# Second feed-forward product of two layers: seven products of quarters in place of eight

## The chip, the core and the metric

The kernel runs on one core of a Trainium2 chip. The number that counts is the device time of one execution in microseconds; the median of several runs is reported. TensorE (PE in the profile) multiplies 128x128 tiles and accumulates in PSUM banks of 128 partitions by 512 float32 columns. VectorE (DVE), ScalarE (ACT) and GpSimd (POOL) work elementwise, and SyncE (SP) issues most of the transfers. Everything here is float32, and each float32 matmul shows as two matmul records and two weight-load records in the trace, so that counts of records are twice the counts of matmuls.

## The reference, cut to what matters

The whole computation is two blocks one after the other. The first block has two layers over 256 tokens of width 1024; each ends in a feed-forward part. The second block (attention, a recurrent mixer, product-key experts) starts from the x that the second layer leaves.

```python
D_MODEL, SEQ, DEPTH, D_FF = 1024, 256, 2, 4 * 1024

def hybrid_layer(x, ...):
    ...                                        # three mixers, gates, x = x + (...) @ w_out
    h = rms_norm(x, g_ffn)
    x = x + jnp.square(jax.nn.relu(h @ w_ff1)) @ w_ff2
    return x
```

What the change touches is the last product, `square(relu(...)) @ w_ff2`: 256 x 4096 by 4096 x 1024, once in each of the two layers.

## The kernel before

**Weights.** SP streams them in items of 4096 columns (2 MB) into a ring of three slots. `ff1_0` to `ff1_7` are 512 output columns each of the first product; `ff2_0` to `ff2_7` are 512 rows each of the second (all 1024 output columns). The first matmul of an item raises `weights.used`, and SP issues the load of item n when item n-2 has begun (line 500, `sp.wait_ge(weights.used, l * N1 + n + 2)`). Behind the last item of layer 1 SP's queue holds two tables of the second block, `con2` and `vec2` (lines 505 and 506, semaphore `const2_landed`), and then the second block's items `mod0` to `mod3`, the input `ctx` (which waits for `layer_done` of layer 1), `q0` and so on.

**First product.** TensorE fills one bank per 256 columns of hidden units; ScalarE takes its ReLU into `fT` (line 981) and VectorE squares it there (line 1284), in 16 steps i, with `ff_ready` behind each.

**Second product.** `fT[:, 4i+k, tile]` is the stationary operand, 128 tokens of tile t = 0 or 1, and 512 columns of a weight row block move. An item is 4 row chunks k, 2 token tiles and 2 column halves, so 16 matmuls of 512 columns. Four banks of `dve_ring` collect the four (tile, half) results over all 8 items. In the last item the order is by banks: (tile 0, half 0), (0, 1), (1, 0), (1, 1), and each bank is handed over when its four matmuls are done. In layer 0 the 8 transposes of the next layer's normed tile 0 (`normed_transposes`, line 539) stand ahead of the last bank's four matmuls.

**Tail of a layer.** VectorE's `tile_norm(l, 2, t, add_fed)` handles one token tile: for each half it adds the bank to x (line 1287) and sums squares (line 1012), then adds the two sums (1014), waits for ScalarE's square root (829), takes the reciprocal (1017), scales into `xn` (1019) and raises `xn_ready`. TensorE's transposes of that tile wait for `xn_ready`; ScalarE then copies tile 0 to `hT` (line 823) and VectorE tile 1 (line 1025), and the next layer's first product `cq` starts: 5 of its 8 matmuls of tile 0, the transposes of tile 1, the rest. After layer 1 the transposes are missing: TensorE goes on with `modulation` of the second block (mod0 to mod3, 8 matmuls each, into `dve_ring` banks), which needs `cond_ready` from GpSimd.

**The rings.** A `PsumRing` hands out four banks in turn. `open` waits until the bank opened four places earlier is free, `take` waits until it is full; both count, so banks must be freed in order. `act_ring` is banks 0 to 3 and `dve_ring` banks 4 to 7.

**GpSimd.** In this stretch it only issues two small loads, and in layer 1, when ScalarE has made `csig` (which waits for `const2_landed`), runs six small operations (lines 1306 to 1314) that end in `cond_ready`.

## Time and profile before

| what | us |
|---|---|
| median of 3 runs (2702.01 to 2710.18) | 2702.71 |
| the profiled execution | 2702.44 |
| its span, first to last instruction | 2700.6 |
| mean granted TensorE clock over the span | 0.977 of full speed |
| PE busy | 2476.3 (92% of the span) |
| DVE busy | 1289.1 (48%) |
| ACT busy | 560.9 (21%) |
| POOL busy | 542.6 (20%) |

Times in the trace are counted from the start of the span. In a timeline row the first number is the start, the second the length from the start of the first to the end of the last instruction merged into the row, then come engine, line, operation, what it writes and reads, and the number of records; brackets tell the idle time of that engine before it, and what ended it. The two second products run from 434 to 545 us and from 963 to 1073 us.

### The profile page before, as it was taken

To read this page: it belongs to the slowest core of one execution; us is meant where nothing else is said; L and a number is where in the kernel's file an instruction comes from. 1 tells how busy PE (TensorE), PEld (TensorE's weight loads), DVE (VectorE), ACT (ScalarE), POOL (GpSimd) and SP (SyncE) were. 2 spreads that over 40 slices of the span, in tenths; PEclk is the share of its full clock that TensorE was granted. 3 is DMA by queue.
4 is the path that set the end of the run, shared out by engine and by line. 5 is a ranking of instruction groups with operands and counts; after the bars stand their busy time and mean duration, and the time that the engine had idled before them with its cause. 6 is when DMAs were issued, how large, how long until landed. Compare 5 with 4: busy or idle time off the path is not lost.

```text
span 2700.6 us, 43865 instructions
## 1 busy us (share of the span) xinstructions
PE 2476.3 (92%) x18244; PEld 1679.0 (62%) x18244; DVE 1289.1 (48%) x2870; ACT 560.9 (21%) x1299; POOL 542.6 (20%) x434
## 2 busy tenths in 40 slices
PE   8999999999999999998899888999998988777787
PEld 6688786476886854444677777888865533332333
DVE  1873310037732101146538444555138677777765
ACT  1243000012430000114333233221002111111111
POOL 0000000000000000000011665640004464454542
PEclk9999999999999999999999999999999988899989
DMA  5333344334233444523453011002439999999997
GB/s 183 151 126 118 131 156 156 134 149 156 101 128 146 156 156 168 221 94 121 159 184 98 17 33 34 18 34 103 156 140 350 420 413 421 421 421 421 421 422 317
DMA packets 91227, 523.70 MB, mean 194 GB/s; under 512 B 39728, under 2 KB 39728, under 8 KB 43440
## 3 DMA queue, kind: packets, MB, share of 16 engines
q0 software_dynamic: 39360, 277.51, 25.2%
q1 hardware_dynamic: 51696, 243.80, 24.2%
q8 instruction: 120, 1.97, 0.3%
q14 instruction: 51, 0.42, 0.0%
HBM read 511.85 MB, written 9.44 MB: 193 GB/s over the span
## 4 chain that ended last, share of the span: by engine, by line
PE 67%; DVE 13%; DMA 10%; issue 4%; DVEq 2%; POOL 2%; ACT 1%; POOLq 1%; ACTq 0%; SPq 0%
PE psum L523 35%; PE psum L1598 23%; DMA mem<-weights,mem 10%; PE psum L2052 4%; DVE mem L2895 4%; DVE mem L2411 3%; PE psum L765 2%; PE psum L539 1%; PE psum L2024 1%; POOL mem L2945 1%; DVE mem L2694 1%; DVEq L2532 1%; POOL mem L3045 1%; POOLq L3002 0%; PE psum L1608 0%
## 5 line engine op out<-in xcount | busy, mean ns | idle before, releaser
L523 PE MATMUL psum<-mem 128*128 128x256 f32 (+10 forms) x4248 | 954.6, 397 | 7.5 <-DVE mem L1079 3.3
L1598 PE MATMUL psum<-mem 64*64 64x64 f32 (+6 forms) x12220 | 882.3, 268 | 59.2 <-DVEq L2698 14.5
L523 PEld LDWEIGHTS psum<-mem 128*128 128x128 f32 (+5 forms) x4248 | 692.1, 182 | 262.5 <-issue 168.2
L1598 PEld LDWEIGHTS psum<-mem 64*64 64x64 f32 (+3 forms) x12220 | 683.3, 150 | 257.4 <-issue 161.6
L2052 PE MATMUL psum<-mem 128*128 128x512 f32 x1024 | 495.4, 641 | 125.4 <-ACT mem L2375 125.3
L2052 PEld LDWEIGHTS psum<-mem 128*128 128x128 f32 x1024 | 205.0, 205 | 409.6 <-issue 240.1
L3045 POOL DMA_INDIRECT mem<-weights,mem x256 | 317.4, 1240 | 524.4 <-PE psum L2052 267.4
L2895 DVE CUSTOM_DVE_ANT_0 mem<-mem 128x1024 f32<-128x1024 f32 x256 | 307.6, 1225 | 139.3 <-DMA mem<-weights,mem 132.6
L2945 POOL TENSOR_TENSOR mem<-mem 128x512 f32<-128x512 f32 (+3 forms) x148 | 205.6, 1402 | 151.2 <-DVEq L2663 116.5
L2411 DVE TENSOR_TENSOR mem<-psum,mem 128x512 f32<-128x512 f32 (+1 forms) x145 | 97.3, 680 | 228.4 <-PE psum L1598 200.2
L2411 DVE TENSOR_TENSOR mem<-mem 128x512 f32<-128x512 f32 (+7 forms) x204 | 127.0, 631 | 88.9 <-ACTq L2160 67.5
L2370 ACT ACTIVATE mem<-mem 128x4 f32<-128x4 f32 (+2 forms) x70 | 14.4, 205 | 513.3 <-DVE mem L2899 513.3
L1284 DVE TENSOR_TENSOR mem<-mem 128x512 f32<-128x512 f32 x32 | 22.2, 692 | 193.7 <-ACTq L982 193.7
L1071 DVE SCALAR_TENSOR_TENSOR mem<-mem 128x256 f32<-128x256 f32 x240 | 105.6, 481 | 9.4 <-issue 0.9
L1304 POOL DMA_DIRECT2D mem<-vectors x1 | 0.5, 537 | 540.5 <-DVEq L1291 540.5
L1287 DVE TENSOR_TENSOR mem<-psum,mem 128x512 f32<-128x512 f32 x8 | 5.5, 691 | 205.5 <-PE psum L523 205.5
L1306 POOL MEMSET mem<- 128x256 f32 x1 | 0.3, 311 | 494.1 <-ACT mem L985 494.1
L3008 POOL DMA_DIRECT2D rates_dram<-mem x16 | 14.2, 892 | 402.4 <-DVEq L2581 402.4
L2375 ACT ACTIVATE mem<-mem 128x128 f32<-128x128 f32 x256 | 82.5, 390 | 32.6 <-DVE mem L2411 30.8
L2292 ACT ACTIVATE mem<-psum 128x512 f32<-128x512 f32 x80 | 47.7, 597 | 132.7 <-PE psum L1598 132.7
L837 ACT ACTIVATE mem<-psum 128x512 f32<-128x512 f32 (+4 forms) x88 | 45.6, 569 | 104.4 <-PE psum L523 100.2
L981 ACT ACTIVATE mem<-psum 128x512 f32<-128x512 f32 x32 | 19.1, 597 | 201.5 <-PE psum L523 201.5
(245 smaller groups left out, 1330.1 us busy)
## 6 DMA issues: line engine op xcount, KB each, us to landing
mem<-weights SPq DMA_DIRECT2D x100, 2048.0 KB, 7.4
rates_dram<-mem POOLq DMA_DIRECT2D x16, 512.0 KB, 5.0
mem<-rates_dram SPq DMA_DIRECT2D x32, 256.0 KB, 4.6
mem<-weights SPq DMA_DIRECT2D x7, 1024.0 KB, 6.8
mem<-weights SPq DMA_DIRECT2D x2, 2176.0 KB, 8.4
mem<-weights,mem POOLq DMA_INDIRECT x256, 26.3
mem<-weights SPq DMA_DIRECT2D x2, 1536.0 KB, 8.1
mem<-weights SPq DMA_DIRECT2D x2, 1152.0 KB, 8.7
```

The lines of the kernel that those rows point to most:

```text
L523: ins = pe.matmul(out, lhsT, rhs, start=start, stop=stop, skip_group_check=skip)
L765: ins = pe.matmul(b, mg[:, k, t * P:(t + 1) * P], w[half][:, k, :], start=k == 0, stop=k == 7)
L837: return A(dst, src(b) if src else b, func).then_inc(act_ring.free, 1)
L1071: v.scalar_tensor_tensor(cacc[:, c, :], src, w, cacc[:, c, :], ALU.mult, ALU.add)
L1598: ins = pe.matmul(out, lhsT, rhs, start=start, stop=stop, skip_group_check=skip)
L2052: last = pe.matmul(psum[:, 4 + 2 * t + half, :], diag[:, n % DIAGS, :], rows_uv[buf_of[n]][:, D + half * 512:D + (half + 1) * 512], start= ...
L2292: A((Dm if j < LEVELS - 1 else DTm)[:, d * 512:(d + 1) * 512], banks[d], ACT.Copy)
L2375: A(diag[:, n % DIAGS, :], ident, ACT.Copy, scale=g1[:, n:n + 1]).then_inc(diag_ready.sem, 1)
L2411: return v.tensor_tensor(o, a, b, op)
L2895: v.tensor_tensor_reduce(u, u, h2[:, t, :], 1.0, 0.0, ALU.mult, ALU.add, actp[:, n:n + 1])
L2945: return pool.tensor_tensor(o, a, b, op)
L3045: pool.indirect_dma_start(out=rows_uv[buf_of[n]], out_offset=None, in_=UV, in_offset=bass.IndirectOffsetOnAxis(ap=eidx_u[:, n:n + 1], axis ...
```

## The change

Each item's product is computed by the seven products of Winograd's form of Strassen's scheme. The item is a 256 x 512 block of `fT` times a 512 x 1024 block of weights. It is cut in quarters: a11, a12 are token tile 0 with the first and the last two row chunks, a21, a22 are tile 1; b11, b12, b21, b22 are the weights by first or last two row chunks and by column half. GpSimd forms four sums of token quarters (each 128 x 256), VectorE four sums of weight quarters (each 128 x 1024), both in two buffers used in turn. TensorE does seven products of two matmuls each, P1 and P2 from plain quarters, then, behind a wait for both kinds of sums, P6, P5, P3, P7, P4. Seven banks collect them over the eight items: P1, P2, P3 in `act_ring`, the others in `dve_ring`. The results are combined once, in the tail of the layer: C11 = P1+P2, C12 = P1+P6+P5+P3, C21 = P1+P6+P7+P4, C22 = P1+P6+P5+P7; ScalarE copies P1 to memory for that.

```diff
+    def quarters(i):
+        f, s = fT[:, 4 * i:4 * i + 2, :], fT[:, 4 * i + 2:4 * i + 4, :]
+        return f[:, :, 0:P], s[:, :, 0:P], f[:, :, P:T], s[:, :, P:T]
+    def weight_quarters(i):
+        w = km_view(weights.view(ITEM[f"ff2_{i}"], 4096), D)
+        return w[:, 0:2, 0:512], w[:, 0:2, 512:D], w[:, 2:4, 0:512], w[:, 2:4, 512:D]
@@ TensorE
-            banks = []
+            names = ("P1", "P2", "P6", "P5", "P3", "P7", "P4")
+            banks = [open_(act_ring, l, "ff2")] + [open_(act_ring, l, "held") for _ in range(2)]
+            banks = dict(zip(("P1", "P2", "P3", "P6", "P5", "P7", "P4"), banks + [open_(dve_ring, l, "ff2") for _ in range(4)]))
+            def product(name, i):
+                ...
+                tokens, w = {"P1": (a11, b11), "P2": (a12, b21), "P3": (s4, b22), "P4": (a22, t4),
+                             "P5": (s1, t1), "P6": (s2, t2), "P7": (s3, t3)}[name]
+                for j in range(2):
+                    last = mm(banks[name], tokens[:, j, :], w[:, j, :], i + j == 0, i == 7 and j == 1)
             for i in range(8):
-                w = km_view(item(l, f"ff2_{i}"), D)
+                item(l, f"ff2_{i}")
                 pe.wait_ge(*ff_ready.at(l, 2 * i + 1))
-                for k, t, half in by_banks if i == 7 else by_rows:
-                    if (i, t, half, k) == (7, 1, 1, 0) and l + 1 < LAYERS:
-                        normed_transposes(l + 1, 0, 0)
-                    ...
+                product("P1", i)
+                product("P2", i)
+                pe.wait_ge(*token_sums_ready.at(l, i))
+                pe.wait_ge(*weight_sums_ready.at(l, i))
+                for name in names[2:]:
+                    if (name, i) == ("P4", 7) and l + 1 < LAYERS:
+                        normed_transposes(l + 1, 0, 0)
+                    product(name, i)
@@ ScalarE
+            A(first_product, act_ring.take(act, "ff2"), ACT.Copy)
+            act.drain().then_inc(first_product_copied.sem, 1)
@@ VectorE
+        def weight_sums(l, i):
+            v.wait_ge(*item_landed(l, f"ff2_{i}"))
+            if i >= 2:
+                v.wait_ge(*item_begun(l, f"ff2_{i - 1}"))
+            ...
+            v.tensor_tensor(t1, b12, b11, ALU.subtract)
+            v.tensor_tensor(t3, b22, b12, ALU.subtract)
+            v.drain()
+            v.tensor_tensor(t2, b22, t1, ALU.subtract)
+            v.drain()
+            v.tensor_tensor(t4, b21, t2, ALU.subtract)
+            v.drain().then_inc(weight_sums_ready.sem, 1)
@@ VectorE, squares
                 v.tensor_tensor(f, f, f, ALU.mult).then_inc(ff_ready.sem, 1)
+                if i == 13:
+                    weight_sums(l, 0)
+            for i in range(1, 8):
+                weight_sums(l, i)
@@ VectorE, tail (add_first, add_second, add_fourth, add_third; tile 1 now takes half 1 first)
+            def add_first(xs):
+                v.wait_ge(*first_product_copied.at(l))
+                v.tensor_tensor(xs, act_ring.peek(v, "layers", "ff2", l), xs, ALU.add).then_inc(act_ring.free, 1)
+                v.drain()
+                v.tensor_tensor(xs, act_ring.peek(v, "layers", "held", 2 * l), xs, ALU.add).then_inc(act_ring.free, 1)
+            def add_second(xs):
+                v.tensor_tensor(first_product, dve_ring.take(v, "ff2"), first_product, ALU.add).then_inc(dve_ring.free, 1)
+                fifth = dve_ring.take(v, "ff2")
+                v.tensor_tensor(xs, fifth, xs, ALU.add)
+                v.tensor_tensor(x[:, 1, 512:D], fifth, x[:, 1, 512:D], ALU.add).then_inc(dve_ring.free, 1)
+                v.drain()
+                v.tensor_tensor(xs, xs, first_product, ALU.add)
+                v.drain()
+                v.tensor_tensor(xs, act_ring.peek(v, "layers", "held", 2 * l + 1), xs, ALU.add).then_inc(act_ring.free, 1)
+            def add_fourth(xs):
+                v.tensor_tensor(first_product, dve_ring.take(v, "ff2"), first_product, ALU.add).then_inc(dve_ring.free, 1)
+                v.drain()
+                v.tensor_tensor(xs, xs, first_product, ALU.add)
+            def add_third(xs):
+                v.tensor_tensor(xs, xs, first_product, ALU.add)
+                v.drain()
                 v.tensor_tensor(xs, dve_ring.take(v, "ff2"), xs, ALU.add).then_inc(dve_ring.free, 1)
@@ GpSimd
+        def token_sums(l, i):
+            pool.wait_ge(*ff_ready.at(l, 2 * i + 1))
+            if i >= 2:
+                pool.wait_ge(*item_begun(l, f"ff2_{i - 1}"))
+            ...                                # s1, s3, drain, s2, drain, s4, drain
+        for i in range(8):
+            token_sums(0, i)
         pool.wait_ge(*layer_done.at(0))
         pool.dma_start(vec, V1[1]).then_inc(vec_landed, 16)
+        for i in range(6):
+            token_sums(1, i)
         pool.wait_ge(*cond_sig_ready.at(0))
         ...
         pool.drain().then_inc(cond_ready.sem, 1)
+        for i in range(6, 8):
+            token_sums(1, i)
```

`ACT_LAYERS` goes from 180 to 184: `act_ring` has six more banks in the two layers, and its two padding banks at the end of layer 1 are gone.

On TensorE, the end of layer 0's second product, items `ff2_6` and `ff2_7`, up to the transposes of tile 1 (L523 and L539 are `mm` and `transposes`). Before:

```order
L523 MATMUL psum<-mem 128x512 [waits ff_ready,weights_landed1]
L523 MATMUL psum<-mem 128x512 x15
L523 MATMUL psum<-mem 128x512 [waits ff_ready,weights_landed2]
L523 MATMUL psum<-mem 128x512 x11
L539 MATMUL psum<-mem 128x128 [waits act_bank_free,xn_ready]
L539 MATMUL psum<-mem 128x128 x3
L539 MATMUL psum<-mem 128x128 [waits act_bank_free]
L539 MATMUL psum<-mem 128x128 x3
L523 MATMUL psum<-mem 128x512 x4
L523 MATMUL psum<-mem 128x384 [waits act_bank_free,weights_landed0,hT_by_act]
L523 MATMUL psum<-mem 128x384 x4
L539 MATMUL psum<-mem 128x128 [waits dve_bank_free,xn_ready]
```

And of the change, from the second wait of `ff2_6` on (L544 is `mm`, L560 `transposes`):

```order
L544 MATMUL psum<-mem 128x512 [waits weight_sums_ready,token_sums_ready]
L544 MATMUL psum<-mem 128x512 x9
L544 MATMUL psum<-mem 128x512 [waits ff_ready,weights_landed2]
L544 MATMUL psum<-mem 128x512 x3
L544 MATMUL psum<-mem 128x512 [waits weight_sums_ready,token_sums_ready]
L544 MATMUL psum<-mem 128x512 x7
L560 MATMUL psum<-mem 128x128 [waits act_bank_free,xn_ready]
L560 MATMUL psum<-mem 128x128 x3
L560 MATMUL psum<-mem 128x128 [waits act_bank_free]
L560 MATMUL psum<-mem 128x128 x3
L544 MATMUL psum<-mem 128x512 x2
L544 MATMUL psum<-mem 128x384 [waits act_bank_free,weights_landed0,hT_by_act]
```

An item has 14 matmuls in place of 16, with a new wait after the fourth. Between the matmuls that complete tile 0 (P3) and the transposes of tile 0 stand two matmuls (P7) in place of four, and behind these transposes two (P4) in place of four.

On GpSimd, the part of layer 1 from its fifth group of token sums to its last. Before, the rows from line 1306 on were the only ones:

```order
L1306 MEMSET mem 128x256 [waits cond_sig_ready]
L1307 ISA
L1307 TENSOR_TENSOR mem<-mem 128x2
L1309 TENSOR_TENSOR mem<-mem 128x8x2
L1310 TENSOR_TENSOR mem<-mem 128x2
L1312 TENSOR_TENSOR mem<-mem 128x2
L1314 COPY mem<-mem 128x128
```

And of the change:

```order
L1392 TENSOR_TENSOR mem<-mem 128x256
L1402 MEMSET mem 128x256 [waits cond_sig_ready]
L1403 TENSOR_TENSOR mem<-mem 128x2
L1405 TENSOR_TENSOR mem<-mem 128x8x2
L1406 TENSOR_TENSOR mem<-mem 128x2
L1408 TENSOR_TENSOR mem<-mem 128x2
L1410 COPY mem<-mem 128x128
L1387 TENSOR_TENSOR mem<-mem 128x256 [waits weights_used,ff_ready]
L1388 TENSOR_TENSOR mem<-mem 128x256
L1390 TENSOR_TENSOR mem<-mem 128x256
L1392 TENSOR_TENSOR mem<-mem 128x256
```

The wait for `cond_sig_ready` and the six operations behind it stand ahead of the token sums of items 6 and 7 of layer 1.

On VectorE, the tail of a layer, from the last add of tile 0 to the last add of tile 1. Before (L1012 is the sum of squares, L1019 the scaling into `xn`):

```order
L1287 TENSOR_TENSOR mem<-psum,mem 128x512 [waits dve_bank_full]
L1012 ISA mem<-mem 128x512
L1012 ISA mem 128x1
L1014 TENSOR_TENSOR mem<-mem 128x1
L1017 RECIPROCAL mem<-mem 128x1 [waits root_ready]
L1019 TENSOR_SCALAR mem<-mem 128x1024
L1287 TENSOR_TENSOR mem<-psum,mem 128x512 [waits dve_bank_full]
L1012 ISA mem<-mem 128x512
L1012 ISA mem 128x1
L1287 TENSOR_TENSOR mem<-psum,mem 128x512 [waits dve_bank_full]
```

And of the change (L1048 is the sum of squares, L1055 the scaling; L1354 adds P3, L1357 P7 and L1364 P4):

```order
L1354 TENSOR_TENSOR mem<-psum,mem 128x512 [waits act_bank_full]
L1048 ISA mem<-mem 128x512
L1048 ISA mem 128x1
L1050 TENSOR_TENSOR mem<-mem 128x1
L1053 RECIPROCAL mem<-mem 128x1 [waits root_ready]
L1055 TENSOR_SCALAR mem<-mem 128x1024
L1357 TENSOR_TENSOR mem<-psum,mem 128x512 [waits dve_bank_full]
L1359 TENSOR_TENSOR mem<-mem 128x512
L1048 ISA mem<-mem 128x512
L1048 ISA mem 128x1
L1362 TENSOR_TENSOR mem<-mem 128x512
L1364 TENSOR_TENSOR mem<-psum,mem 128x512 [waits dve_bank_full]
```

In a whole tail eleven adds of 512 columns stand where four stood, seven for tile 0 and the common sums, and four behind tile 0's `xn`, where two were.

## Rows read from the trace of the kernel before

**Rows 1.** The page: busy us of each engine (share of the span) xinstructions

```profile
PE 2476.3 (92%) x18244; PEld 1679.0 (62%) x18244; DVE 1289.1 (48%) x2870; ACT 560.9 (21%) x1299; POOL 542.6 (20%) x434
```

**Rows 2.** Windows inside the second products: busy us (records), clock, DMA share, GB/s

```profile
core 0: us, PE busy (x) PEld busy (x) DVE busy (x) ACT busy (x) POOL busy (x), PEclk, DMA share, GB/s
460.00:500.00 40.00, 40.00 (x94) 17.68 (x94) 0.00 (x0) 0.00 (x0) 0.00 (x0) 1.00 0.42 158
1000.00:1040.00 40.00, 40.00 (x94) 17.68 (x93) 0.00 (x0) 0.00 (x0) 0.00 (x0) 1.00 0.44 166
```

**Rows 3.** Timeline: last ReLU of layer 0, then VectorE's whole tail of that layer

```profile
434.26 0.60 ACT L981 ACTIVATE mem<-psum 128x512 f32<-128x512 f32 x1 [6.31 <-PE psum L523]
...
533.83 0.69 DVE L1287 TENSOR_TENSOR mem<-psum,mem 128x512 f32<-128x512 f32 x1 [98.21 <-PE psum L523]
534.66 0.69 DVE L1012 CUSTOM_DVE_ANT_0 mem<-mem 128x512 f32<-128x512 f32 x1
...
537.26 0.69 DVE L1287 TENSOR_TENSOR mem<-psum,mem 128x512 f32<-128x512 f32 x1 [1.91 <-PE psum L523]
...
539.66 0.76 DVE L1019 TENSOR_SCALAR mem<-mem 128x1024 f32<-128x1024 f32 x1
540.70 0.69 DVE L1287 TENSOR_TENSOR mem<-psum,mem 128x512 f32<-128x512 f32 x1 [0.28 <-PE psum L523]
...
545.06 0.69 DVE L1287 TENSOR_TENSOR mem<-psum,mem 128x512 f32<-128x512 f32 x1 [2.85 <-PE psum L523]
```

**Rows 4.** Timeline of PE and ACT around the two groups of transposes, layer 0

```profile
540.50 1.09 PE L539 MATMUL psum<-mem 128*128 128x128 f32 x8
...
548.29 1.09 PE L539 MATMUL psum<-mem 128*128 128x128 f32 x8
...
541.25 2.17 ACT L823 ACTIVATE mem<-psum,mem 128x128 f32<-128x128 f32 x8 [1.87 <-PE psum L539]
```

**Rows 5.** Timeline: SP's last loads of layer 1, then csig and GpSimd's work behind it

```profile
1032.53 0.33 SPq L501 DMA_DIRECT2D mem<-weights  x1
...
1043.00 0.22 ACT L985 ACTIVATE mem<-mem 128x16 f32<-128x16 f32 x1 [78.01 <-DMA mem<-vectors]
...
1043.28 0.31 POOL L1306 MEMSET mem<- 128x256 f32 x1 [494.11 <-ACT mem L985]
...
1045.13 0.29 POOL L1314 COPY mem<-mem 128x128 f32<-128x128 f32 x1
```

**Rows 6.** GpSimd adds and VectorE beside them: groups (mean ns), and timeline

```profile
L2945 POOL TENSOR_TENSOR mem<-mem 128x256 f32<-128x256 f32 x1 | 0.7, 676 | 18.7 <-DVEq L2623 18.7
...
L2945 POOL TENSOR_TENSOR mem<-mem 128x256 f32<-128x256 f32 x2 | 2.2, 1127 | 0.0
...
L2411 DVE TENSOR_TENSOR mem<-mem 128x1024 f32<-128x1024 f32 x18 | 22.1, 1226 | 69.0 <-ACTq L2160 67.5
```

**Rows 7.** Timeline: end of layer 1 and start of the second block

```profile
1062.58 0.69 DVE L1287 TENSOR_TENSOR mem<-psum,mem 128x512 f32<-128x512 f32 x1 [98.21 <-PE psum L523]
...
1073.44 3.64 PE L1598 MATMUL psum<-mem 128*32 128x512 f32 x32 [0.59 <-issue]
1078.11 1.95 PE L1598 MATMUL psum<-mem 128*128 128x2 f32 x16 [1.03 <-DVEq L2486]
1083.23 3.64 PE L1598 MATMUL psum<-mem 128*32 128x512 f32 x16 [3.18 <-DMA mem<-weights]
1088.17 1.93 PE L1598 MATMUL psum<-mem 128*32 128x512 f32 x16 [1.30 <-DMA mem<-weights]
```

**Rows 8.** Windows around pauses of TensorE, columns as in Rows 2

```profile
292.00:293.00 1.00, 0.00 (x0) 0.00 (x0) 0.91 (x3) 0.00 (x0) 0.00 (x0) 1.00 0.00 0
...
1080.00:1081.00 1.00, 0.05 (x1) 0.00 (x0) 0.17 (x1) 0.00 (x0) 0.00 (x0) 0.86 0.94 393
...
1084.00:1085.00 1.00, 1.00 (x12) 0.26 (x8) 0.00 (x0) 0.00 (x0) 0.00 (x0) 0.50 0.99 426
1087.00:1088.00 1.00, 0.00 (x0) 0.00 (x0) 0.63 (x1) 0.00 (x0) 0.00 (x0) 0.73 0.96 397
```

More of the change, by code:

```diff
@@ L46, in sections @@
     return out
-ACT_LAYERS = 180
+ACT_LAYERS = 184
 SECTIONS_ACT = sections(("layers", 1, ACT_LAYERS), ("attention", 1, 152))
@@ L488, in build_program, with item_landed, item_begun @@
     w1_off, _ = offsets(ITEMS1)
+    def item_landed(l, name):
+        n = ITEM[name]
+        loads = sum(1 for m in range(n % SLOTS, N1, SLOTS) if ITEMS1[m][1])
+        return weights.landed[n % SLOTS], (l * loads + weights.loads_before(n)) * 16
+    def item_begun(l, name):
+        return weights.used, SLOTS + l * N1 + ITEM[name] + 1
+    def quarters(i):
[4 more added lines that the diff above has]
+        return w[:, 0:2, 0:512], w[:, 0:2, 512:D], w[:, 2:4, 0:512], w[:, 2:4, 512:D]
     def layers_sp(sp):
@@ L791, in layers_pe @@
             for i in range(8):
-                w = km_view(item(l, f"ff2_{i}"), D)
+                item(l, f"ff2_{i}")
                 pe.wait_ge(*ff_ready.at(l, 2 * i + 1))
-                by_rows = [(k, t, half) for k in range(4) for t in range(TT) for half in range(2)]
-                by_banks = [(k, t, half) for t in range(TT) for half in range(2) for k in range(4)]
-                for k, t, half in by_banks if i == 7 else by_rows:
-                    if (i, t, half, k) == (7, 1, 1, 0) and l + 1 < LAYERS:
-                        normed_transposes(l + 1, 0, 0)
-                    if i == 0 and k == 0:
-                        banks.append(open_(dve_ring, l, "ff2"))
-                    last = mm(banks[2 * t + half], fT[:, 4 * i + k, t * P:(t + 1) * P],
-                              w[:, k, half * 512:(half + 1) * 512], i + k == 0, i == 7 and k == 3)
-                    if i == 7 and k == 3:
-                        last.then_inc(dve_ring.full, 1)
+                product("P1", i)
@@ L1003, in layers_v, with tile_norm @@
         v.drain()
-        def tile_norm(l, i, t, add=None):
-            for half in range(2):
+        def tile_norm(l, i, t, add=None, halves=(0, 1)):
+            for half in halves:
                 cols_ = slice(half * 512, (half + 1) * 512)
```

27 lines of the change are left out of this document (25 added, 2 removed).

## The prediction, made before the changed kernel ran

> **What bounds the kernel now.** I read the page's busy times first [rows 1], then the windows over the second products, then the timeline of each engine at their ends. TensorE is busy 92% of the span [rows 1], and inside the second products it is busy 100% at full clock while VectorE, ScalarE and GpSimd do nothing and the transfers take 0.42 to 0.44 of the DMA engines [rows 2]. So there a matmul less is time less, the new elementwise work finds idle engines, and what needs care is the two ends, where TensorE waits for VectorE's norms, and whatever else the idle engines have queued.
>
> **A matmul.** From the last ReLU of layer 0 to VectorE's first add of a finished bank are 533.83 - 434.26 = 99.57 us [rows 3]. Both follow the end of a bank, and between these ends lie seven items of 16 and 4 more matmuls, 116: 0.858 us each. An item takes 13.73 us now and 14 x 0.858 = 12.02 us with 14 matmuls. If nothing else moved, 32 matmuls fewer would give 27.5 us. The matmuls keep their shape. Accumulating in one bank twice running costs nothing new: the last item does it now, four in a row, at 3.43 us for four (533.83, 537.26, 540.70) [rows 3].
>
> **Sums, most items.** VectorE's four differences of 128x1024 cost 1.23 us each [rows 6], some 5.1 us with drains. GpSimd's four adds of 128x256 cost 0.68 to 1.13 us each [rows 6], 3 to 5 us. From item 2 on both start when the item before has begun (about one matmul, 1.0 us, into it: the load that follows the beginning of item 5, started at 1031.48 as worked out below, is issued at 1032.53 [rows 5]) and are wanted 3.43 us into their own item, so they have 12.02 + 3.43 - 1.0 = 14.4 us. They cost nothing. The first item's weight sums stand on VectorE between squares 13 and 14, which are 6.9 us apart (6.31 us of ScalarE's idle time and its 0.60 [rows 3]); 5.1 us fit. Without that cover each microsecond over 14.4 would be paid at every item. A load for item n has from the beginning of n-2 some 24 us; the traffic there fills 0.44 of the engines [rows 2], and 14% less time raises it to about 0.5.
>
> **Items 0 to 6 of layer 0:** 14 matmuls fewer, 12.0 us gained.
>
> **Item 7 and the tail of layer 0,** counted from the start of the item (now 533.83 - 3.43 - 0.20 = 530.20; 0.20 us is the lag between TensorE's going on, 540.50 [rows 4], and VectorE's add, 540.70 [rows 3]). Products end each 1.72 us. VectorE can take the fourth, P5, at 7.07. It adds it twice (second start 0.61 later, an estimate from 0.69 us adds that overlap slightly), then needs dependent steps of 0.83 us (533.83 to 534.66 [rows 3]): the common sum at 8.51, P3 at 9.34, though P3 was ready at 8.78. From that add to TensorE's transposes are 540.50 - 537.26 = 3.2 us [rows 3, 4]: they start at 12.54. TensorE has finished P7 at 10.30 and pauses 2.2 us, where now it pauses not at all. Then transposes (0.93) and P4 to 15.2; ScalarE needs until 12.54 + 0.75 + 2.17 + 0.1 = 15.5 [rows 4] for `hT`, so another 0.3 us. VectorE, in order behind tile 0, starts P7's add at 12.55, the next at 13.38, squares at 14.21, the add of half 0 at 14.91, P4's at 15.74, and the transposes of tile 1 follow 3.2 us later, at 18.95. Now they come at 548.29 - 530.20 = 18.09 [rows 4]. The item loses 0.9 us instead of gaining 1.7. Layer 0 gives 12.0 - 0.9 = 11.1 us.
>
> **Item 6 of layer 1.** In layer 1 GpSimd waits for `cond_sig_ready` ahead of its sums for item 6. Now item 7 starts at 1062.58 - 3.63 = 1058.95 [rows 7], item 5 two items earlier at 1031.48. The last load is issued at 1032.53, `con2` and `vec2` queue behind it, and `csig` comes at 1043.00 [rows 5], 11.5 us after item 5's start. All of this hangs on item 5's start, so it holds in the change. GpSimd's six operations run from 1043.28 to 1045.42 [rows 5], so its sums for item 6 can start 14.0 us after item 5's start. TensorE wants them at 12.02 + 3.43 = 15.45. At 0.68 us an add and 0.3 for drains they are ready at 17.0: a pause of 1.6 us. But VectorE's differences for item 7 start at 12.02 + 1.0, beside them. Beside VectorE operations of about 512 columns (0.69 us) GpSimd's add took 1.127 in place of 0.676 us [rows 6], 0.45 more; beside 1024 columns (1.23 us) I scale that to 0.80. Three of the four differences are left, so 4 x 0.68 + 3 x 0.80 + 0.3 = 5.4 us, ready at 19.4: a pause of **4.0 us**. I take this, since the rows show the two engines hindering each other. The upper bound is three whole differences waited out, 4 x 0.68 + 3 x 1.23 + 0.3 = 6.7, a pause of 5.2 us.
>
> The Trainium skill, SBUF — State Buffer, section Who interferes with whom, says that a VectorE instruction with two SBUF inputs contends with a GpSimd instruction that reads SBUF, through a shared port that one of them holds for its whole instruction. By that rule the pause is the upper bound and the time 1.2 us later than forecast. The trace agrees in kind, 1.127 beside 0.676 us [rows 6].
>
> **Item 7 of layer 1 and the second block.** TensorE ends P4 at 12.0 instead of 13.7. But mod0's bank in `dve_ring` is free only when VectorE has added P7 (12.55 + 0.69 = 13.25), mod1's when it has added P4 (16.4); now mod0 starts at 1073.44 - 1058.95 = 14.5 [rows 7] and mod1 at 16.3. mod2 waits for its load, which is issued when mod0 has begun and came 1083.23 - 1073.44 = 9.8 us behind it [rows 7]: 23.1 instead of 24.3, just behind the small matmuls that wait for VectorE's copies (now to 21.1, then to 23.0). mod3 too waits for its load. I take 1.2 us of gain, with 0 and 1.7 as ends. Layer 1 gives 12.0 - 4.0 + 1.2 = 9.2 us.
>
> **Sum.** 11.1 + 9.2 = 20.3 us. The profiled execution took 2702.44, 0.27 below the median of 2702.71, so the sum gives 2682.1 against it and **2682.3 us** against the median. What follows is released in turn by TensorE and moves along.
>
> **Rivals.**
> (a) *The sums of item 6 are in time.* Speaks for it: a GpSimd add at 0.68. Against: even then 1.6 us are missing. The constants would have to land 1.6 to 4.0 us sooner. Gain 24.3, time 2678.
> (b) *The clock falls in a new pause.* With TensorE idle 1.88 us the granted clock stayed at 1.00 (2.4 GHz); through 1077 to 1083, idle but for 1.95 us of two-column matmuls, it fell to 0.50 (1.2 GHz) at about 1080.8 and came back at about 1087.5 [rows 7, 8], 4.3 us after work resumed; the modulation's 16 records took 3.64 us there against 32 before. Work resumed for 4.3 us at half speed loses 2.2 us. The pause of 4.0 us is longer than any that kept the clock. One fall gives 2684.5, both pauses 2686.7.
> (c) *Slower: the sums pace every item.* If GpSimd's group took longer than 14.4 us, each item would stretch by the rest. At 16.1 us a group, or 3.9 us an add, the gain is gone; at 5 us an add a group takes 20.3, an item 12.0 + 5.9 = 17.9 us against 13.7 now, and 14 such items make the kernel some 59 us longer, 2762. The costliest 128x256 add in the trace is 1.13 us [rows 6].
> (d) *It doesn't save what it says:* waits in mid-item or the other operand buffers slow the matmul stream. 0.3 us at each of 16 waits would give 2687, a record of 0.49 us instead of 0.43 the whole gain. The start of an item carries two waits now at no visible cost [rows 2].
>
> **How the numbers follow.** The forecast, with pauses of 1.6 to 5.2 us, spans 2679.5 to 2684 and gets 0.58; (a) 0.12; (b) 0.18; (c) 0.02; (d) 0.10, of which 0.06 at 2684 to 2690 and 0.04 with most of the gain lost. The range from 2677 to 2688 takes in the first three and part of (d). A measurement of this kernel can tell about 0.3%, 8.1 us, from no change. Faster by more: 0.94; within: 0.04; slower by more: 0.02.
>
> **What would show it.** TensorE's stream in the second products at 0.429 us a record with no pause in items 0 to 5 of either layer; in layer 1 one pause of about 4 us fifteen microseconds after item 5's start, ended by GpSimd; in layer 0 a pause of about 2.2 us ahead of the transposes of tile 0, ended by VectorE; GpSimd's adds longer beside VectorE's differences; `xn` of tile 1 19 us after item 7's start; mod1 waiting for VectorE. Wrong it would be with pauses at every item, with none at item 6 of layer 1, or with half clock in the second products.

## The result, and the profile after

The changed kernel took 2688.86 us in the median of 5 runs (2684.01 to 2690.26), the kernel before 2708.38 in 5 runs beside them (2702.01 to 2711.72). The ratio is 0.9931, with a 95% interval from 0.9911 to 0.995: faster, by 13.5 to 24 us. The forecast was 2682.3 us with a range of 2677 to 2688. The sign and the size of the gain (20.3 forecast, 19.5 between these medians) came out, and the time itself lies 0.86 us above the range: of the 6.6 us by which it misses 2682.3, 5.7 are the base, which the forecast took at 2702.71.

The page of after, busy us of each engine as in [rows 1], and two windows inside the second products, as in [rows 2]:

```profile
PE 2461.6 (92%) x18180; PEld 1673.8 (62%) x18180; DVE 1389.5 (52%) x2948; ACT 562.1 (21%) x1301; POOL 625.6 (23%) x498
...
core 0: us, PE busy (x) PEld busy (x) DVE busy (x) ACT busy (x) POOL busy (x), PEclk, DMA share, GB/s
460.00:500.00 40.00, 40.00 (x95) 17.71 (x94) 21.78 (x15) 0.00 (x0) 22.90 (x15) 1.00 0.50 183
985.00:1025.00 40.00, 40.00 (x94) 17.67 (x93) 17.64 (x13) 0.00 (x0) 14.22 (x9) 1.00 0.50 193
```

TensorE still runs through at full clock, with as many records in 40 us as before, and VectorE (busy 0.54 and 0.44 of the two windows) and GpSimd (0.57 and 0.36) now work beside it. The traffic went from 0.42 to 0.50 of the DMA engines.

The end of layer 0's second product. First ScalarE's last ReLU, then VectorE's add of P3 and its add of P4, then TensorE (against [rows 3, 4]):

```profile
435.36 0.60 ACT L1014 ACTIVATE mem<-psum 128x512 f32<-128x512 f32 x1 [6.31 <-PE psum L544]
...
528.49 0.69 DVE L1354 TENSOR_TENSOR mem<-psum,mem 128x512 f32<-128x512 f32 x1
...
534.79 0.69 DVE L1364 TENSOR_TENSOR mem<-psum,mem 128x512 f32<-128x512 f32 x1
...
531.79 1.09 PE L560 MATMUL psum<-mem 128*128 128x128 f32 x8 [2.06 <-DVEq L1056]
532.73 1.88 PE L544 MATMUL psum<-mem 128*128 128x512 f32 x4
534.81 3.49 PE L544 MATMUL psum<-mem 128*128 128x384 f32 x10 [0.20 <-ACTq L858]
538.14 1.04 PE L560 MATMUL psum<-mem 128*128 128x128 f32 x8
```

From the last ReLU to the transposes of tile 1 are 538.14 - 435.36 = 102.78 us, before 548.29 - 434.26 = 114.03 [rows 3, 4]: 11.25 us less.

Layer 1, around the wait of item 6. GpSimd's first small operation behind the wait for the condition and its last; its sums for item 6, and the first of item 7; VectorE's differences for item 5 (first) and item 7 (all); TensorE:

```profile
1026.02 0.31 POOL L1402 MEMSET mem<- 128x256 f32 x1 [15.72 <-ACT mem L1018]
...
1027.48 0.29 POOL L1410 COPY mem<-mem 128x128 f32<-128x128 f32 x1
1028.00 1.42 POOL L1387 TENSOR_TENSOR mem<-mem 128x256 f32<-128x256 f32 x1 [0.24 <-issue]
1029.39 1.70 POOL L1388 TENSOR_TENSOR mem<-mem 128x256 f32<-128x256 f32 x1
1031.23 1.52 POOL L1390 TENSOR_TENSOR mem<-mem 128x256 f32<-128x256 f32 x1
1032.89 1.52 POOL L1392 TENSOR_TENSOR mem<-mem 128x256 f32<-128x256 f32 x1
1034.65 0.72 POOL L1387 TENSOR_TENSOR mem<-mem 128x256 f32<-128x256 f32 x1 [0.24 <-issue]
...
1015.50 1.23 DVE L1064 TENSOR_TENSOR mem<-mem 128x1024 f32<-128x1024 f32 x1 [5.79 <-PE psum L544]
...
1027.52 1.32 DVE L1064 TENSOR_TENSOR mem<-mem 128x1024 f32<-128x1024 f32 x1 [7.06 <-PE psum L544]
1028.76 1.74 DVE L1065 TENSOR_TENSOR mem<-mem 128x1024 f32<-128x1024 f32 x1
1030.58 1.59 DVE L1067 TENSOR_TENSOR mem<-mem 128x1024 f32<-128x1024 f32 x1
1032.24 1.59 DVE L1069 TENSOR_TENSOR mem<-mem 128x1024 f32<-128x1024 f32 x1
...
1034.51 22.56 PE L544 MATMUL psum<-mem 128*128 128x512 f32 x48 [4.53 <-POOLq L1393]
```

TensorE pauses 4.53 us, ended by GpSimd. Its 48 records behind the pause take 22.56 us, where 48 x 0.429 = 20.6. The clock tells why; windows, columns as in [rows 2]:

```profile
1034.00:1036.00 2.00, 1.49 (x3) 0.73 (x4) 0.00 (x0) 0.00 (x0) 1.76 (x3) 0.79 0.00 0
1036.00:1038.00 2.00, 2.00 (x3) 0.81 (x3) 0.00 (x0) 0.00 (x0) 1.50 (x3) 0.50 0.00 0
1038.00:1040.00 2.00, 2.00 (x5) 0.87 (x4) 0.00 (x0) 0.00 (x0) 0.00 (x0) 0.86 0.00 0
```

It falls to 0.50 (1.2 GHz) just behind the pause and is back by 1040. The start of the second block (against [rows 7]):

```profile
1058.21 1.93 PE L1696 MATMUL psum<-mem 128*32 128x512 f32 x16 [1.13 <-DVE mem L1357]
1061.18 1.92 PE L1696 MATMUL psum<-mem 128*32 128x512 f32 x16 [1.05 <-DVE mem L1364]
1065.57 6.89 PE L1696 MATMUL psum<-mem 128*128 128x2 f32 x32 [2.46 <-DVEq L2584]
1073.01 1.92 PE L1696 MATMUL psum<-mem 128*32 128x512 f32 x16 [0.55 <-DMA mem<-weights]
```

### The profile page after: what moved, and what is told of

Its sections match the earlier page's. It is cut to its first block, busy times and chain, and to the rows that moved or that the text cites. A ratio compares the mean times of both kernels' runs of the same rounds, so it can differ in the third digit from the quotient of the medians.

```text
span 2688.5 us, 44031 instructions
## 1 busy us (share of the span) xinstructions
PE 2461.6 (92%) x18180; PEld 1673.8 (62%) x18180; DVE 1389.5 (52%) x2948; ACT 562.1 (21%) x1301; POOL 625.6 (23%) x498
## 4 chain that ended last, share of the span: by engine, by line
PE 65%; DVE 13%; DMA 10%; issue 5%; POOL 2%; DVEq 2%; ACT 1%; POOLq 1%; ACTq 0%; SPq 0%
PE psum L544 33%; PE psum L1696 24%; DMA mem<-weights,mem 10%; PE psum L2150 4%; DVE mem L2993 4%; DVE mem L2509 3%; PE psum L786 2%; PE psum L560 1%; POOL mem L3143 1%; PE psum L2122 1%; POOL mem L3043 1%; DVE mem L2792 1%; POOLq L3100 0%; PE psum L1706 0%; DVEq L2630 0%
## 5 line engine op out<-in xcount | busy, mean ns | idle before, releaser
L544 PE MATMUL psum<-mem 128*128 128x256 f32 (+9 forms) x4184 | 928.8, 394 | 12.5 <-POOLq L1393 4.5
L544 PEld LDWEIGHTS psum<-mem 128*128 128x128 f32 (+5 forms) x4184 | 679.9, 181 | 253.8 <-issue 152.5
L2150 PE MATMUL psum<-mem 128*128 128x512 f32 x1024 | 495.8, 641 | 124.4 <-ACT mem L2473 123.4
L1387 POOL TENSOR_TENSOR mem<-mem 128x256 f32<-128x256 f32 x16 | 22.7, 1418 | 897.9 <-DVE mem L1334 672.8
L786 PE MATMUL psum<-mem 128*128 128x512 f32 x128 | 59.2, 623 | 3.8 <-DVEq L1323 3.8
L2792 DVE STREAM_TRANSPOSE mem<-mem 128x512 f32<-128x512 f32 x64 | 45.5, 711 | 27.2 <-ACTq L2391 23.4
```

Of the source, the lines that this page charges most:

```text
L544: ins = pe.matmul(out, lhsT, rhs, start=start, stop=stop, skip_group_check=skip)
L786: ins = pe.matmul(b, mg[:, k, t * P:(t + 1) * P], w[half][:, k, :], start=k == 0, stop=k == 7)
L2150: last = pe.matmul(psum[:, 4 + 2 * t + half, :], diag[:, n % DIAGS, :], rows_uv[buf_of[n]][:, D + half * 512:D + (half + 1) * 512], start= ...
L2792: v.transpose(DTm[:, d * 512:(d + 1) * 512], Dm[:, d * 512:(d + 1) * 512])
```

## The experiments

Two milestones divide each traced execution: the start of `q0`'s products (the first row of 128x512 records behind `mod3` and its transposes), up to which all of the change lies, and the end of the span.

| kernel | q0 starts, us | from there to the end, us | time of the traced execution, us |
|---|---|---|---|
| before, first trace | 1095.92 | 1604.7 | 2702.44 |
| before, second (e7) | 1096.54 | 1610.0 | 2708.31 |
| before, third (e12) | 1098.77 | 1609.3 | 2709.92 |
| after | 1080.76 | 1607.7 | 2690.26 |
| after again (e1) | 1083.96 | 1609.9 | 2695.67 |
| after again (e8) | 1082.19 | 1605.1 | 2689.14 |
| after again (e10) | 1080.60 | 1604.1 | 2686.46 |
| token sums first (e2) | 1073.43 | 1605.2 | 2680.38 |
| token sums first again (e9) | 1074.40 | 1608.2 | 2684.41 |
| differences wait (e3) | 1075.15 | 1603.9 | 2680.97 |
| P3 late (e4) | 1082.34 | 1608.9 | 2692.96 |
| tail in another order (e5) | 1074.35 | 1604.1 | 2680.23 |
| pauses filled (e6) | 1081.10 | 1600.7 | 2683.64 |
| sums first, one pause filled (e11) | 1073.52 | 1606.3 | 2681.61 |

**The changed kernel again.** No edit; three times, each beside other kernels on its chip.

> The changed kernel again, beside the kernel before on the same chip. Theory (the sum of the prediction holds and the miss came from the baseline, whose three runs shown read 2702.71 where five read 2708.38): before minus after is 20 us, with 3 more or less, whatever the two levels are, and two executions of the same kernel differ by how many stretches of half clock (1.2 GHz) they catch. Rival (the gain of the product is partly given back in the second block, where the profile of after was 3.0 us longer from the first q0 matmul to the end): before minus after is 12 to 16 us, and the stretch from the first q0 matmul to the end is again longer than 1604.7 us by 3 us.

> The changed kernel once more, beside which the two kernels that follow are read. The ratio to the kernel before should again lie between 0.989 and 0.994, with a pause of TensorE of 4.5 us ahead of item 6 of the second layer's second product, and a median of 2686 to 2690 us. My theory of the missed time: the kernel before has its centre at 2708 to 2710 us and the change takes 20 to 22 us from it.

> The changed kernel again, on one chip with the two kernels that follow. Ratio to the kernel before 0.990 to 0.994; the pause of 4.5 to 4.9 us ahead of item 6 of the second layer is there, and behind it the clock is at half for 1.4 to 3 us worth of records.

Medians 2687.40, 2685.45 and 2687.66 us, ratios 0.9907 (0.9894 to 0.992), 0.9915 (0.9902 to 0.9929) and 0.9923 (0.9909 to 0.9936). The pause at item 6 was 4.50, 4.86 and 4.43 us, and the clock fell behind it each time: the 48 records took 22.29, 23.91 and 22.56 us. The medians of before beside them are 22.8, 22.7 and 20.8 us higher, so the difference of about 20 us came again and the rival's 12 to 16 did not, though in the first of these traces the part behind q0 was longer again, by 5 us where the rival had 3. For the second I had expected a median of 2686 to 2690 and a pause of 4.5 us; it had 2685.45 and 4.86. There GpSimd's last operation ahead of the sums ran beside a VectorE difference and took 1.22 us in place of 0.29, so the sums began later:

```profile
1026.34 1.22 POOL L1410 COPY mem<-mem 128x128 f32<-128x128 f32 x1
```

**The queue order on GpSimd.** The sums of items 6 and 7 go ahead of the wait for the condition.

```diff
-        for i in range(6):
+        for i in range(8):
             token_sums(1, i)
         pool.wait_ge(*cond_sig_ready.at(0))
         ...
-        for i in range(6, 8):
-            token_sums(1, i)
```

> GpSimd's token sums of items 6 and 7 of layer 1 are moved ahead of its wait for cond_sig_ready. Theory: the pause of 4.53 us in item 6 of layer 1 goes, and with it the half clock behind it, which cost 1.9 us in the profile of after; cond_ready comes about 9 us into item 7's time but mod0 starts later still, so nothing takes its place: 4.5 to 6.5 us faster than e1_after, all eight items of layer 1 at 12.02 us. Rival (the new items are bound by the sums everywhere, or a later wait takes the pause over): less than 2 us.

> The changed kernel with the token sums of the second layer's last two items ahead of the wait for the next stage's condition, a second time. My theory (the queue order on GpSimd and nothing else makes the pause, and the fall of the clock goes with it): no pause in the second layer, q0 near 1073 us, 4.5 to 6.5 us less than the changed kernel beside it. Rival (the 5.6 us of the first time were in part chance of the clock later in the program): 3 us or less.

Medians 2681.81 us (ratio 0.9898, 0.9884 to 0.9913) and 2683.62 (0.9902, 0.9884 to 0.9919), 5.6 and 4.0 us less than the changed kernel beside them. TensorE's row in e2, and GpSimd's last operation for the condition, which now comes 7.6 us later:

```profile
1019.51 30.20 PE L544 MATMUL psum<-mem 128*128 128x512 f32 x70
1050.86 1.92 PE L1694 MATMUL psum<-mem 128*32 128x512 f32 x16 [1.14 <-DVE mem L1357]
...
1035.07 0.29 POOL L1410 COPY mem<-mem 128x128 f32<-128x128 f32 x1
```

The pause is gone and nothing takes its place: the condition is wanted at 1050, 15 us later. In the traces q0 starts 6.2 to 10.5 us before that of the changed kernel. It is the order of GpSimd's queue that makes the pause; what makes it as long as it is, the next experiment shows. The second measurement fell a little short of the 4.5 us that I had set as the lower end. Each pair of medians alone is near the noise (0.9898 and 0.9907 to the same runs of before, with intervals that overlap); over all nine runs against the twenty of the changed kernel the means are 4.7 us apart, with a 95% interval of about 1.8 to 7.5.

**The two engines kept apart.** GpSimd's queue as in the changed kernel, but VectorE's differences of item 7 wait for the sums of item 6.

```diff
         def weight_sums(l, i):
             ...
+            if (l, i) == (LAYERS - 1, 7):
+                v.wait_ge(*token_sums_ready.at(l, 6))
```

> VectorE's weight differences of item 7 of layer 1 wait until GpSimd's token sums of item 6 are done; the rest is the changed kernel. Theory (GpSimd's four adds, 1.42 to 1.70 us each beside VectorE's differences, take 0.72 us alone, as they do for item 7): they end about 3.0 us after their start, the pause in item 6 falls from 4.5 to about 1.7 us, and the kernel is 2.8 us faster than e1_after, up to 4.7 if the clock no longer falls behind the pause. Rival (the adds are slow for another reason, such as TensorE reading the same memory): they stay at 1.4 to 1.7 us and the pause stays at 4.5.

Median 2684.56 us (0.9909, 0.9894 to 0.9923), 2.8 us less than e1, which the medians can't tell from nothing (e1's ratio is 0.9907); the trace shows it. GpSimd's four adds for item 6 (first and last), the first for item 7 beside VectorE, then TensorE:

```profile
1027.85 0.72 POOL L1389 TENSOR_TENSOR mem<-mem 128x256 f32<-128x256 f32 x1 [0.24 <-issue]
...
1030.27 0.72 POOL L1394 TENSOR_TENSOR mem<-mem 128x256 f32<-128x256 f32 x1
1031.23 1.75 POOL L1389 TENSOR_TENSOR mem<-mem 128x256 f32<-128x256 f32 x1 [0.24 <-issue]
...
1031.10 20.87 PE L544 MATMUL psum<-mem 128*128 128x512 f32 x48 [1.30 <-POOLq L1395]
```

Alone an add takes 0.72 us, beside VectorE 1.42 to 1.75, though TensorE works beside most of the former and pauses beside most of the latter. So of the 4.53 us pause 1.3 are the late start and the rest is the two engines hindering each other. Behind 1.30 us of pause the clock stays, and the 48 records take 20.87 us.

**P3 late.** In the last item P7 before P3.

```diff
-                for name in names[2:]:
+                for name in names[2:] if i < 7 else ("P6", "P5", "P7", "P3", "P4"):
```

> The last item takes P7 ahead of P3 (P1, P2, P6, P5, P7, P3, P4), so tile 0 is complete one product later; the rest is the changed kernel. Theory (VectorE's chain from P3's add sets both groups of transposes): P3's add starts at 10.5 us after item 7's start in place of 9.2, the transposes of tile 0 in layer 0 at 13.7 in place of 12.5 and those of tile 1 at 20.1 in place of 18.9; in layer 1 mod0 and mod1 start 1.2 us later. 1 to 2.5 us slower than e1_after. Rival (TensorE's own work sets the end of the layer, the order does not matter): no difference over 0.5 us in either place.

Median 2692.91 us (0.9937, 0.9925 to 0.9949), 5.5 us more than e1, where 1 to 2.5 were expected. Layer 0 in e4: VectorE's add of P3, now ended by TensorE, and the two groups of transposes:

```profile
528.36 0.69 DVE L1354 TENSOR_TENSOR mem<-psum,mem 128x512 f32<-128x512 f32 x1 [1.36 <-PE psum L544]
...
531.66 1.97 PE L560 MATMUL psum<-mem 128*128 128x128 f32 x8 [3.34 <-DVEq L1056]
...
540.43 1.04 PE L560 MATMUL psum<-mem 128*128 128x128 f32 x8
```

The pause grew by 1.28 us, as expected, and the clock fell in it: the transposes of tile 1 come 8.77 us behind those of tile 0, 6.35 in after. In layer 1 `mod0` waits 2.42 us in place of 1.13. So P3 first in the last item is worth its place; the e1 it is compared with had a fall in layer 0 too, and I can't tell the 3 us left over from chance. The traces don't show them: q0 starts at 1082.34 us in e4 and at 1080.60 to 1083.96 in the four of the changed kernel.

**The tail in another order,** with the token sums first:

```diff
@@ add_second, behind P1+P6 (x11 and x12 are the halves of tile 1)
+                v.tensor_tensor(xs, first_product, xs, ALU.add)
+                v.tensor_tensor(x12, first_product, x12, ALU.add)
@@ tile_norm of tile 0, between the sum of squares and the wait for the root
+                v.tensor_tensor(x11, first_product, x11, ALU.add)
@@ add_fourth, all of it (add_third keeps only its last add)
+                seventh = dve_ring.take(v, "ff2")
+                v.tensor_tensor(xs, seventh, xs, ALU.add)
+                v.tensor_tensor(x11, seventh, x11, ALU.add).then_inc(dve_ring.free, 1)
@@ TensorE, layer 0
-                    if (name, i) == ("P4", 7) and l + 1 < LAYERS:
-                        normed_transposes(l + 1, 0, 0)
                     product(name, i)
+            if l + 1 < LAYERS:
+                normed_transposes(l + 1, 0, 0)
```

> The changed kernel with the token sums of the second layer's last two items issued ahead of the wait for the next stage's condition (so without the 4.5 us pause), and with the last item's sums on VectorE in another order: the first and the sixth product are added to the second token tile as they come, the seventh goes straight to where it belongs, and in the first layer the fourth product stands ahead of the transposes of the first token tile. My theory (the tail of the item is a chain of VectorE's adds behind the products): the third product's add starts 8.8 us after the item's start in place of 9.2, the second tile's transposes start 18.4 to 18.5 us after it in place of 18.9; in the second layer the first condition product comes at 13.6 us (13.3 before), the second at 15.4 us in place of 16.3, and what follows about 1 us earlier. In all about 1.3 us less than with the sums first alone, 6 to 8 us less than the changed kernel: 2679 to 2682 us. Rival: the tail is set by the copies of the transposed tiles and their products on TensorE, and then the order of the adds changes nothing, 5 to 6 us less than the changed kernel.

Median 2680.23 us (0.9901, 0.9885 to 0.9916), 5.2 us less than e8: no better than the token sums alone (0.9898 and 0.9902). Layer 1 in e5:

```profile
1052.28 3.64 PE L1701 MATMUL psum<-mem 128*32 128x512 f32 x32 [1.74 <-DVE mem L1368]
1058.11 6.99 PE L1701 MATMUL psum<-mem 128*128 128x2 f32 x32 [2.18 <-DVEq L2589]
...
1074.35 15.67 PE L1701 MATMUL psum<-mem 128*128 128x512 f32 x32 [2.22 <-DMA mem<-weights]
```

From the first add of item 7 to the small products (128x2) are now 17.17 us in place of 18.10 in e2 (1058.11 - 1040.94, 1058.21 - 1040.11), 0.93 less, as worked out. But q0 then waits 2.22 us for its load, where in e2 it waited 1.21 for VectorE, and starts 33.41 us behind that add (33.32 in e2). Layer 0 lost: P3's add came 0.34 us sooner and the add ahead of the root gave 0.6 back, and with P4 first TensorE waits 1.92 us for ScalarE's copies behind the transposes. The clock fell there too (10 records in 5.19 us in place of 3.49), and the transposes of tile 1 came 20.8 us behind the item's start, where 18.4 to 18.5 were expected and e2 has 20.1 with a fall. So the result is the rival's, nothing, though in layer 1 it is a load that takes the gain.

**The pauses filled.** Matmuls with unused results ahead of the two waits.

```diff
+                if (l, i) == (LAYERS - 1, 6):
+                    filler(i, 5)
                 pe.wait_ge(*token_sums_ready.at(l, i))
                 ...
                     if (name, i) == ("P4", 7) and l + 1 < LAYERS:
+                        filler(i, 2)
                         normed_transposes(l + 1, 0, 0)
```

> The changed kernel with matmuls added whose results are not used: five in the second layer's item 6 ahead of the pause in which TensorE waits for the token sums, and two in the first layer's last item ahead of the transposes of the first token tile. They keep TensorE busy in a part of these pauses and move nothing that the other engines wait for. My theory (the clock falls to half because of these pauses, and the price of a fall is 1.4 to 1.9 us each): the sums still end at the same time, item 6 goes on at the same time, but its 48 records then take 20.6 us in place of 22.3 to 22.6, and the time is 1.4 to 3 us below the changed kernel's, 2684 to 2687 us. Rival (the falls come by chance and not from these pauses, or the pause is the sums' alone): the clock falls as before and there is no difference, or 0.4 us more for each matmul that outlasts its pause.

Median 2684.39 us (0.9914, 0.99 to 0.9928), 1.1 us less than e8. TensorE in e6 at both places (L831 is the filler), and in the second block:

```profile
528.35 1.88 PE L831 MATMUL psum<-mem 128*128 128x512 f32 x4
530.57 1.09 PE L560 MATMUL psum<-mem 128*128 128x128 f32 x8 [0.34 <-DVEq L1065]
...
536.91 1.04 PE L560 MATMUL psum<-mem 128*128 128x128 f32 x8
...
1026.91 4.46 PE L831 MATMUL psum<-mem 128*128 128x512 f32 x10
1031.52 20.87 PE L544 MATMUL psum<-mem 128*128 128x512 f32 x48
...
1068.33 3.64 PE L1705 MATMUL psum<-mem 128*32 128x512 f32 x16 [2.48 <-DMA mem<-weights]
```

At both places the clock stays. In layer 0 this needs a comparison, as it stays in some unfilled traces too: here TensorE resumes at 530.57 us (531.24 in e11, below), and the unfilled traces that resumed at 530.53 to 531.39 all fell. From the transposes of tile 0 to those of tile 1 are 6.34 us (7.76 in e8, where it fell), and the 48 records take 20.87 us (23.91). That is 1.4 + 3.0 us. But of it 3.9 are gone by q0: from mod0 to q0 are 27.58 us, 23.64 in e8, since here the clock fell in the wait ahead of `mod3`, whose 16 records take 3.64 in place of 1.92 us: `mod3` begins 14.8 us behind mod0 in e6 and in after alike, and from there to q0 are 12.77 us in e6 and 7.75 in after. At item 6 the pause causes the fall: it comes with the pause in five traces of five, and not in e6, where the pause is filled, in e2, e5, e9 and e11, where there is none, or in e3, where it is 1.30 us. A fall that is avoided there can be paid at another pause.

**Both.** The token sums first, and `filler(i, 2)` in layer 0.

> The same as the one before, and in the first layer's last item two matmuls more, whose results are not used, in the 2.06 us in which TensorE waits for the first token tile's norm. My theory: the clock does not fall there; where it fell it cost 1.4 us, and it fell in about half of the executions traced so far, so 0.7 us less on the mean than the kernel before it in this list, at the edge of what can be told. Rival: no difference, or worse by up to 0.4 us if the added matmuls delay the transposes.

Median 2682.62 us (0.9904, 0.9887 to 0.992), 1.0 us less than e9. The transposes are 6.35 us apart, 7.77 in e9. The traces agree; the medians can't tell so little.

**The kernel before again.**

> The kernel before once more, for a second trace of it. My theory: the execution that I predicted from, with a span of 2700.7 us, is at the lower end of what this kernel takes, because it kept the full clock through pauses that other executions do not; the median here is 2706 to 2711 us, and the trace shows more stretches at half clock than the first one, among them one or both of those behind the 1.9 us pauses at 292 and 820 us. Both layers' second products run without a pause as before. Rival: the first trace is typical, the median is 2701 to 2704 us, and the change saves only 14 us.

> The kernel before a third time, for its trace. The two traced executions of it so far took 2702.4 and 2708.3 us (q0 of the second block started at 1095.9 and 1096.5 us), the four traced ones of the changed kernel 2686.5 to 2695.7 us (q0 at 1080.6 to 1084.0): 15 us apart, where the medians of all runs are 21 apart. If the traced ones of before were on the lucky side, this one takes 2708 to 2712 us, and the clock's falls that make it longer are seen in it, behind q0 or ahead of it. If they were not, it takes 2702 to 2707 us with q0 at 1096 us, and the 6 us stay open.

Medians 2706.48 us (2702.6 to 2712.0, 11 runs) and 2709.65 us (2704.87 to 2713.28, 10 runs). TensorE at `mod3`, then the windows behind it, in the second trace; then both in the third:

```profile
1086.55 3.64 PE L1598 MATMUL psum<-mem 128*32 128x512 f32 x16 [1.25 <-DMA mem<-weights]
...
1090.00:1100.00 10.00, 7.96 (x40) 5.42 (x37) 6.05 (x16) 2.23 (x5) 0.00 (x0) 0.67 0.99 421
...
1088.47 3.64 PE L1598 MATMUL psum<-mem 128*32 128x512 f32 x16 [1.26 <-DMA mem<-weights]
...
1090.00:1100.00 10.00, 7.96 (x46) 5.16 (x39) 4.46 (x12) 2.04 (x4) 0.00 (x0) 0.67 1.01 427
```

In the first trace `mod3` took 1.93 us [rows 7] and the same window ran at 1.00; behind q0 it needs 4.6 to 5.3 us less than the others. It was at the lower end of what this kernel does. The first of the two medians and the third trace (2709.92 us) lie where I had expected them, and q0 in that trace comes at 1098.77 us in place of 1096. Of the pauses that I had named, the clock fell behind the one at 292 us in the third trace only, behind the one at 820 us in none.

## Why the prediction was right in its parts and missed the time

**The base: the step that failed.** "the sum gives 2682.1 against it and **2682.3 us** against the median", and the range beside it. It took the baseline for a fixed number. That median was of three runs, 2702.71, with the third at 2710.18, and the profiled execution stood next to it. With the two further runs of the same set it is 2708.38, and all 74 runs of the kernel before on five occasions have the median 2708.31 (2702.01 to 2713.93); 20 runs of the changed one 2687.53 (2680.44 to 2695.67). They are 20.8 us apart, and 20.3 off the wider base give 2688.0. A spread of 8 us was in view and stood in no bound. Beside this step a second one failed, which the gain of 20.3 hides: the clock's fall behind the pause of item 6 was put as a rival and stood in the sum at nothing. It is worked out below.

**A matmul and an item: right.** 0.858 us a matmul, no pause in items 0 to 5; 70 records of e2 take 30.20 us, 0.431 each.

**Sums hidden: right,** with the room that was worked out. Beside each other, in an item of layer 0, GpSimd's four take 6.8 us and VectorE's four 6.2, more than forecast, against 14.4.

**Tail of layer 0: right to a tenth where the clock stays.** Item 7 starts at 519.27, from its first product's end at 521.19 as the prediction counts it. P3's add comes 9.22 us behind (9.34 forecast), the transposes of tile 0 at 12.52 (12.54), the pause is 2.06 (2.2), those of tile 1 come at 18.87 (18.95). The gain is 11.25 us (11.1).

**Item 6 of layer 1: right in kind, the pause mis-sized by half a microsecond.** GpSimd's sums started 13.5 us after item 5's start (1028.00, against 1034.51 - 4.53 - 15.45 = 1014.53), 0.5 sooner than forecast, and lasted 6.4 us in place of 5.4. The 0.80 us for an add beside a 1024-column difference, scaled from a smaller case, was right: the four take 0.70, 0.98, 0.80 and 0.80 us more than the 0.72 of an add alone. What was too small is the count. The forecast had three adds stretched, with VectorE's first difference all but over when GpSimd begins; GpSimd began half a microsecond sooner, beside that first difference, and VectorE's slow down as well (1.59 to 1.74 in place of 1.23 us), so all four were stretched. The pause is 4.53 (4.0, upper bound 5.2).

By the Trainium skill, SBUF — State Buffer, section Who interferes with whom, one of the two holds the port for a whole instruction, and the upper bound would hold. The trace is near it: GpSimd's four take 6.4 us, against 6.7 for the bound, and beside each other, behind the first, a pair takes 1.66 to 1.84 us from start to start, alone 0.72 + 1.23 = 1.95.

**The clock behind the pause: a rival that came true, and the term that the sum lacked.** Rival (b) had 0.18 and 2.2 us a fall. Behind the pause of 4.4 to 4.9 us the clock fell in five of five traces, at 1.4 to 3.0 us (48 records in 22.29 to 23.91 against 20.87). Behind the one of 2.06 us in layer 0 it fell in four of seven (not in after, e3, e10), at 1.2 to 1.4. Where it kept the clock there, it mostly lost it at the pause of 1.88 us at 812 us, ahead of the `out` product in layer 1 (the next one over 1.2 us), which did no harm in before. Windows of e8, which fell at 531, and of after, which did not:

```profile
812.00:822.00 10.00, 9.36 (x22) 4.29 (x23) 1.86 (x4) 0.00 (x0) 0.00 (x0) 1.00 0.54 210
...
812.00:822.00 10.00, 9.71 (x19) 4.30 (x20) 0.82 (x3) 0.00 (x0) 0.00 (x0) 0.83 0.55 210
```

Of the five traces at full clock through the end of layer 0 (after, e3, e10 and the filled e6 and e11) four fell at 814, of the other six of the changed program none, of the three of before none. So ten of these eleven executions (all but e6) pay one fall at the end of layer 0 or at 812, 1.2 to 1.7 us, and those with the pause one behind item 6.

These falls look like chance, but the traces order them by the time at which TensorE resumes behind the pause, in us from the start of the span:

| pause of TensorE | the clock fell, resumed at | it stayed, resumed at |
|---|---|---|
| 1.88 us, layer 0, all 14 traces | 292.58 to 293.15 (7) | 293.43 to 294.13 (7) |
| 2.06 us, end of layer 0, the 7 traces that have it | 530.53 to 531.39 (4) | 531.60 to 531.79 (3) |
| 1.88 us, layer 1, all 14 traces | 811.74 to 812.29 (4) | 811.07 (1), 812.50 to 814.59 (6), before: 822.08 to 822.76 (3) |

A fall at one pause moves the next: from the first resumption to the second are 238.64 us with a fall and 236.95 without, from the second to the third 281.7 to 282.0 with one and 280.50 without. That is enough to carry an execution from one side of a bound to the other, and it would explain why a clock kept at 531 us was mostly lost at 812. The bounds are read off the same traces, and no run moved only the start of a pause, so the cause is not shown.

The prediction had given the pause and the fall as two cases, though the only comparable pause in the trace [rows 8] showed the fall. Both falls belonged into the forecast: some 3.5 us.

**Item 7 of layer 1: right.** mod0 came 13.3 us after the item's start (13.25), mod1 16.3 (16.4), and the gain by q0, counted from the item's start, is 1.1 us (1.2). Over all traces it is 0.6 on the mean (37.4 us from that start to q0, before 38.0), since in e1 the clock fell at `mod3` and these 40.8 us hold some 5 us of half clock.

**How it adds up, and what stays open.** The change ends at q0. There the four traces of the changed kernel are 15.2 us ahead on the mean of the three of before (1081.88 against 1097.08). Forecast were 20.3; 0.5 more of pause, some 2 us for the fall at item 6 and 1.5 for the other leave 16.3, 1.1 more than the traces have; the smaller gain of item 7 is half of that. Behind q0 they differ by 1.3 us, for no reason of the change. But the medians of all runs are 20.8 apart, 4.3 more than the traces show. The four traced executions lie above the median of the 20 or near it, the three of before lower in theirs on the mean; seven are few for clocks that fall in one execution and not in the next. Whether the rest is that, I can't say. That 20.3 agrees so well with 20.8 is in part luck: with the right base and the terms that the traces show, the forecast would have been 2708.3 - 16.3 = 2692.0 us, further from the measured 2687.53 than 2688.0 is.

**Rivals (a), (c), (d)** fell: a pause there is, no item is paced by the sums, and the stream has no wait in mid-item.

**A version better than both** is the changed kernel with the token sums ahead of the wait for the condition, one move in GpSimd's queue: 2681.81 and 2683.62 us, ratios 0.9898 and 0.9902.

## What to carry to other kernels

Where work is handed to an engine that was idle, read what else stands in its queue: the 32 matmuls saved were worth 27 us, and one wait for a small load, ahead of eight adds on GpSimd, took 4 to 6 us back (medians; 6 to 10 at q0 in the traces) until the adds went first. Price the clock's fall together with a pause of some microseconds, not as a rival to it. And state a forecast as a difference, with the spread of the baseline's own runs as a term of the range: three runs and one trace put this base 6 us low.

## What the runs showed of the hardware that I had not expected

- GpSimd's 128x256 add and VectorE's 128x1024 difference, both from memory to memory, take 0.72 and 1.23 us alone and 1.42 to 1.77 and 1.59 to 1.75 together. Both slow down, nearly as if they took turns. GpSimd's copy of 128x128 took 1.22 us in place of 0.29 beside such a difference (e8).
- A pause of 2.06 us was followed by half clock in four traces of seven, one of 1.88 us (at 292 us, the same in all kernels) in seven of fourteen: the same program falls in one execution and not in the next. In these traces the two kinds are parted by when TensorE resumes: up to 293.15 us it fell, from 293.43 on it did not.
- A fall that is avoided was often paid at a later pause: at 814 us behind a kept clock at 531 in four traces of five, and in e6 at `mod3`. Why is not shown; the shift of 1.2 to 1.7 us that a fall gives to all that follows is one explanation.
- Of a span of 2700 us the part behind q0, the same code in all kernels here, varies from 1600.7 to 1610.0 us.
